# Making the memory keys and values inside the token stage of a hybrid encoder layer

## The edit

`memory_kv` is no longer a phase. Its steps are put at the head of `token_pass`: after the first tile's mixer output is turned and split, TensorE turns the memory tokens and makes keys and values, in the banks of the token stage, and only then starts the first output projection. The load of the first four slices of `w_out` is issued by the token stage itself, ahead of the other four. ScalarE and VectorE split the first four slices of `w_out` one at a time between the heads of keys, and the other four after them; the query weights are split after the values are taken. The temporary tiles lie in the space of weights that are written later, and the first `add_x` now comes after the split of the query weights. The body of `memory_kv`, shown above, is taken out of the file; its lines in the diff are left out here.

```diff
-def token_pass(nc, a, k, s, out, mkT, mv, aff, w):
+def token_pass(nc, a, k, s, out, mkT, mv, mt, w_kv, aff, w):
 
 
 
@@ -1354,13 +1257,18 @@
     MC = MEM // P
     LAST = TILES - 1
     with Phase(nc, "token") as p:
+        oh, ol = (p.sb(n, [P, MEM_HEADS, P], F32R) for n in ("oh", "ol"))
+        hh, hl = (p.sb(n, [P, KD, P], F32R) for n in ("hh", "hl"))
+        wqh, wql = (p.sb(n, [P, KD, MEM_W], F32R) for n in ("wqh", "wql"))
+        with Phase(nc, "memory") as lent:
+            mT, trash = lent.sb("mT", [P, KD, MEM]), lent.sb("trash", [P, D])
+            k_raw, k_sq, k_root = (lent.sb(n, [P, MEM_HEADS, MEM]) for n in ("k_raw", "k_sq", "k_root"))
+        wmh, wml = (p.sb(n, [P, MEM_HEADS, D], F32R) for n in ("wmh", "wml"))
         woh, wol = (p.sb(n, [P, KM, D], F32R) for n in ("woh", "wol"))
-        wqh, wql = (p.sb(n, [P, KD, MEM_W], F32R) for n in ("wqh", "wql"))
-        wmh, wml = (p.sb(n, [P, MEM_HEADS, D], F32R) for n in ("wmh", "wml"))
+        g_kv, gk, gq, gain, stat = (p.sb(n, shape) for n, shape in (
+            ("g_kv", [P, KD]), ("gk", [P, 1]), ("gq", [P, 1]), ("gain", [P, 1]), ("stat", [P, 3, MC])))
         mix, x1 = p.sb("mix", [P, D]), p.pair("x1", [P, D])
         mh, ml = (p.sb(n, [P, KM, P], F32R) for n in ("mh", "ml"))
-        hh, hl = (p.sb(n, [P, KD, P], F32R) for n in ("hh", "hl"))
-        oh, ol = (p.sb(n, [P, MEM_HEADS, P], F32R) for n in ("oh", "ol"))
         x2, h3 = p.sb("x2", [P, D]), p.sb("h3", [P, D])
         h3T = p.pair("h3T", [P, KD, P])
         w_r, b_r, g_m = p.sb("w_r", [P, KD, EXPERTS]), p.sb("b_r", [P, EXPERTS]), p.sb("g_m", [P, KD])
@@ -1382,7 +1290,13 @@
         psc = [p.ps(f"psc{u}", [P, 2, MEM]) for u in range(PAIRS)]
         po = p.ps("po", [P, MEM_HEADS, P])
 
+        pk, pss, pv = [x[:, 0, :] for x in psc], [x[:, 0:MEM] for x in acc[0:2]], [acc[2][:], po[:].rearrange("p h q -> p (h q)")]
+        pmT = [x[:, 0:MEM] for x in pt]
         x_in, wo_in, wm_in = p.pair_of_sems("x_in"), p.sem("wo_in"), p.sem("wm_in")
+        w_first, gains_in, gain_ready, m_ssq, m_ms, m_rstd, m_scaled, m_turned, mT_ready = (
+            p.sem(n) for n in ("w_first", "gains_in", "gain_ready", "m_ssq", "m_ms", "m_rstd", "m_scaled", "m_turned", "mT_ready"))
+        k_done, k_squared, raw_ready, k_ssq, root_ready, inv_ready, k_ready, v_done, v_ready = (
+            p.sem(n) for n in ("k_done", "k_squared", "raw_ready", "k_ssq", "root_ready", "inv_ready", "k_ready", "v_done", "v_ready"))
         mix_in, wq_in, gm_in, router_in, g_in, x2_out, h3_out = (
             p.sem(n) for n in ("mix_in", "wq_in", "gm_in", "router_in", "g_in", "x2_out", "h3_out"))
         wo_high, wo_low, wq_high, wq_low, wm_high, wm_low = (
@@ -1413,6 +1327,10 @@
                 sp.dma_start(mix[:], s["mix"][n + 1]).then_inc(mix_in, 16)
 
             load_mix(0)
+            sp.dma_start(g_kv[:], a["mem_kv_norm_g"][0].rearrange("(k p) -> p k", p=P)).then_inc(gains_in, 16)
+            sp.dma_start(gk[:], a["mem_k_norm_g"].rearrange("o d -> d o")).then_inc(gains_in, 16)
+            sp.dma_start(gq[:], a["mem_q_norm_g"].rearrange("o d -> d o")).then_inc(gains_in, 16)
+            sp.dma_start(w[:], a["w_out"][0][0:4 * P].rearrange("(r p) n -> p r n", p=P)).then_inc(w_first, 16)
             for c in range(4, KM):
                 sp.dma_start(staged[c - 4], a["w_out"][0][c * P:(c + 1) * P]).then_inc(wo_in, 16)
             sp.dma_start(g_m[:], a["norm_mem_g"][0].rearrange("(k p) -> p k", p=P)).then_inc(gm_in, 16)
@@ -1449,6 +1367,10 @@
             pool.memset(half4[:], -0.5).then_inc(half_set, 1)
             pool.wait_ge(half_set, 1)
 
+            for j in range(MC):
+                pool.wait_ge(m_ms, j + 1)
+                pool.tensor_tensor(stat[:, 2, j:j + 1], stat[:, 1, j:j + 1], k["half"][:], ALU.pow).then_inc(m_rstd, 1)
+
             def normalise(n, u):
                 pool.wait_ge(rtot_ready, 2 * n + u + 1)
                 pool.tensor_tensor(pr[:, 2 * u:2 * u + 2], pr[:, 2 * u:2 * u + 2],
@@ -1488,6 +1410,8 @@
                 pe.wait_ge(ml_ready, 2 * n + 2)
                 if half == 0 and n >= 2:
                     pe.wait_ge(x2_ready, 2 * (n - 2) + 2)
+                if n == 0:
+                    pe.wait_ge(root_ready, MEM_HEADS)
                 if half == 1:
                     pe.wait_ge(qs_ready, n)
                 for c in range(KM):
@@ -1520,12 +1444,16 @@
             def turn_queries(n):
                 pe.wait_ge(qs_ready, n + 1)
                 pe.wait_ge(ol_ready, n)
+                if n == 0:
+                    pe.wait_ge(v_ready, MC)
                 for h in range(MEM_HEADS):
                     mm = pe.transpose(po[:, h, :], qs[:, h * P:(h + 1) * P], k["ident"][:])
                 mm.then_inc(q_turned, 1)
 
             def scores(n):
                 pe.wait_ge(qT_ready, n + 1)
+                if n == 0:
+                    pe.wait_ge(k_ready, MEM_HEADS)
                 for u in range(PAIRS):
                     if n >= 1:
                         pe.wait_ge(exped, 2 * (n - 1) + u + 1)
@@ -1589,7 +1517,36 @@
                     mm = pe.matmul(acc[2][:, 0:EXPERTS], h3T[n % 2][:, c, :], w_r[:, c, :], start=(c == 0), stop=(c == KD - 1))
                 mm.then_inc(logits_done, 1)
 
+            def sum_squares(h):
+                pe.wait_ge(k_squared, h + 1)
+                if h >= 2:
+                    pe.wait_ge(root_ready, h - 1)
+                pe.matmul(pss[h % 2], k["ones"][:], k_sq[:, h], start=True, stop=True).then_inc(k_ssq, 1)
+
             turn_mix(0)
+            pe.wait_ge(ml_ready, 2)
+            pe.wait_ge(m_scaled, MC)
+            for c in range(KD):
+                if c >= 2:
+                    pe.wait_ge(mT_ready, c - 1)
+                for j in range(MC):
+                    mm = pe.transpose(pmT[c % 2][:, j * P:(j + 1) * P], mt[:, j, c * P:(c + 1) * P], k["ident"][:])
+                mm.then_inc(m_turned, 1)
+            pe.wait_ge(mT_ready, KD)
+            for h in range(MEM_HEADS):
+                if h >= 2:
+                    pe.wait_ge(raw_ready, h - 1)
+                for c in range(KD):
+                    mm = pe.matmul(pk[h % 2], w_kv[:, c, h * P:(h + 1) * P], mT[:, c, :], start=(c == 0), stop=(c == KD - 1))
+                mm.then_inc(k_done, 1)
+                if h >= 1:
+                    sum_squares(h - 1)
+            for j in range(MC):
+                for c in range(KD):
+                    mm = pe.matmul(pv[j], mT[:, c, j * P:(j + 1) * P], w_kv[:, c, MEM_W:2 * MEM_W], start=(c == 0), stop=(c == KD - 1))
+                mm.then_inc(v_done, 1)
+                if j == 0:
+                    sum_squares(MEM_HEADS - 1)
             for n in range(LAST + 3):
                 if n <= LAST:
                     project_out(n, 0)
@@ -1621,6 +1578,7 @@
         @block.scalar
         def _(act):
             def high_out(c):
+                act.wait_ge(w_first, 16)
                 if c >= 4:
                     act.wait_ge(wo_in, 16 * (KM - 4))
                 act.activation(woh[:, c, :], w[:, c] if c < 4 else staged[c - 4], ACT.Copy).then_inc(wo_high, 1)
@@ -1683,11 +1641,30 @@
                     act.wait_ge(h3_turned, 2 * n + q + 1)
                     act.activation(h3T[n % 2][:, 4 * q:4 * q + 4, :], pt[q][:].rearrange("p (j q) -> p j q", j=4), ACT.Copy).then_inc(h3T_ready, 1)
 
-            for c in range(4):
-                high_out(c)
+            for j in range(MC):
+                act.wait_ge(m_rstd, j + 1)
+                act.activation(mt[:, j], mt[:, j], ACT.Copy, scale=stat[:, 2, j:j + 1]).then_inc(m_scaled, 1)
             high_mix(0)
+            act.wait_ge(gains_in, 48)
+            for c in range(KD):
+                act.wait_ge(m_turned, c + 1)
+                act.activation(mT[:, c, :], pmT[c % 2], ACT.Copy, scale=g_kv[:, c:c + 1]).then_inc(mT_ready, 1)
+            for h in range(MEM_HEADS):
+                high_out(h)
+                act.wait_ge(k_done, h + 1)
+                act.activation(k_sq[:, h], pk[h % 2], ACT.Square).then_inc(k_squared, 1)
+                act.activation(k_raw[:, h], pk[h % 2], ACT.Copy).then_inc(raw_ready, 1)
+                if h >= 1:
+                    act.wait_ge(k_ssq, h)
+                    act.activation(k_root[:, h - 1], pss[(h - 1) % 2], ACT.Sqrt, bias=k["eps"][:], scale=1.0 / MEM_DIM).then_inc(root_ready, 1)
             for c in range(4, KM):
                 high_out(c)
+            act.wait_ge(v_done, 1)
+            act.activation(mv[:, 0], pv[0], ACT.Copy).then_inc(v_ready, 1)
+            act.wait_ge(k_ssq, MEM_HEADS)
+            act.activation(k_root[:, MEM_HEADS - 1], pss[(MEM_HEADS - 1) % 2], ACT.Sqrt, bias=k["eps"][:], scale=1.0 / MEM_DIM).then_inc(root_ready, 1)
+            act.wait_ge(v_done, MC)
+            act.activation(mv[:, 1], pv[1], ACT.Copy).then_inc(v_ready, 1)
             act.wait_ge(gm_in, 16)
             act.wait_ge(wq_in, 16)
             for c in range(KD):
@@ -1704,6 +1681,7 @@
```

(30 more changed lines are left out.)

## What the kernel has to compute

```python
def rmsnorm(x, g):
    y = x * lax.rsqrt(jnp.mean(x * x, axis=-1, keepdims=True) + EPS)
    return y * g
...
def memory_cross_attention(h, memn, w_q, w_kv, q_g, k_g, w_o):
    q = rmsnorm((h @ w_q).reshape(B, S, 4, 128), q_g)      # h: (1, 2048, 1024)
    k, v = jnp.split(memn @ w_kv, 2, axis=-1)              # memn: (1, 256, 1024), w_kv: (1024, 1024)
    k = rmsnorm(k.reshape(B, M, 4, 128), k_g)
    v = v.reshape(B, M, 4, 128)
    s = jnp.einsum('bshd,bmhd->bhsm', q, k) * (128 ** -0.5)
    p = jax.nn.softmax(s, axis=-1)
    o = jnp.einsum('bhsm,bmhd->bshd', p, v).reshape(B, S, 512)
    return o @ w_o
...
    x = x + parallel_head_group_mixer(...)                 # ends with (1024 columns) @ w_out
    x = x + memory_cross_attention(rmsnorm(x, norm_mem_g), rmsnorm(mem, mem_kv_norm_g), ...)
```

## Where the time went without the edit

| What | Value |
|---|---|
| Time, median of 3 runs | 2798.02 us |
| The profiled execution: its time, its span | 2793.16 us, 2791.4 us |
| Granted TensorE clock, mean of the span | 0.966 of full speed |
| PE busy in the span | 2586.3 us (93%) |
| DVE, ACT busy in the span | 1370.4 us (49%), 1093.9 us (39%) |
| Last matmuls of the mixer end, first scores of tile 0 start | 966.8 us, 1062.2 us |
| PE busy, granted clock, 1013 to 1032 us | 12.0 of 19 us, 0.73 |
| PE busy, granted clock, 1044 to 1056 us | 5.8 of 12 us, 0.57 |
| PE busy, granted clock, 1072 to 1192 us | 117.1 of 120 us, 1.00 |
| One slice of `w_out`: high part, low part | 1.06 us on ACT, 1.23 us on DVE |
| Matmuls of one head of keys at full clock, its reciprocal | 3.62 us on PE, 1.75 us on DVE |

### One profiled run, no edit

The page is one execution under the profiler, slowest core; times in us unless marked ns, Lnnn a source line. Parts: engine busy times, 40 slices in busy tenths (PEclk is TensorE's granted clock), DMA queues, the critical chain, the costliest instruction groups (busy, mean ns, idle before and its releaser), DMA issues. The chain is left out here.

```text
span 2791.4 us, 43659 instructions
## 1 busy us (share of the span) xinstructions
PE 2586.3 (93%) x17109; PEld 2304.4 (83%) x17109; DVE 1370.4 (49%) x2623; ACT 1093.9 (39%) x2144; POOL 327.9 (12%) x429
## 2 busy tenths in 40 slices
PE   7999999957999878999999379999999999999997
PEld 5887799946888757888888369999999999999996
DVE  5535610035666634333333565555555555555553
ACT  5533211124666533333232134444444444444442
POOL 2000000012333301111111100000000000000000
PEclk9999999979999989999999679999999999999999
DMA  5212111157767441211111336666666666666662
GB/s 170 88 63 66 60 58 61 47 149 205 184 170 180 120 149 46 84 68 61 61 61 61 113 122 211 211 212 206 204 210 211 206 203 206 204 207 204 204 208 65
DMA packets 295232, 392.16 MB, mean 140 GB/s; under 512 B 24192, under 2 KB 236160, under 8 KB 295040
## 3 DMA queue, kind: packets, MB, share of 16 engines
q1 hardware_dynamic: 285824, 355.96, 40.2%
q0 software_dynamic: 9216, 33.56, 4.7%
HBM read 324.19 MB, written 65.27 MB: 140 GB/s over the span
## 5 line engine op out<-in xcount | busy, mean ns | idle before, releaser
L2208 PE MATMUL moe_pg<-moe_xh,moe_guh 128*128 128x256 f32 x2048 | 582.9, 285 | 4.5 <-DVE moe_xl L2296 4.5
L2208 PE MATMUL moe_pg<-moe_xl,moe_guh 128*128 128x256 f32 x2048 | 580.4, 283 | 0.0
L2208 PE MATMUL moe_pg<-moe_xh,moe_gul 128*128 128x256 f32 x2048 | 580.3, 283 | 0.0
L2208 PEld LDWEIGHTS moe_pg<-moe_xh,moe_guh 128*128 128x128 f32 x2048 | 393.4, 192 | 14.4 <-DVE moe_xl L2296 11.2
L2208 PEld LDWEIGHTS moe_pg<-moe_xl,moe_guh 128*128 128x128 f32 x2048 | 393.6, 192 | 3.2
L2208 PEld LDWEIGHTS moe_pg<-moe_xh,moe_gul 128*128 128x128 f32 x2048 | 393.5, 192 | 0.0
L2285 DVE TENSOR_TENSOR moe_gul<-lists_gu,moe_guh 128x2048 fp32r<-128x2048 f32 x128 | 293.4, 2292 | 180.6 <-ACT moe_guh L2233 180.6
L2233 ACT ACTIVATE moe_guh<-lists_gu 128x2048 fp32r<-128x2048 f32 x128 | 243.2, 1900 | 59.9 <-PEq L2165 59.9
L2255 ACT ACTIVATE moe_gs<-moe_pg 128x256 f32<-128x256 f32 x128 | 49.0, 383 | 527.7 <-PE moe_pg L2208 527.7
L2195 PE MATMUL moe_py<-moe_wdh,moe_hh 128*128 128x512 f32 x512 | 205.9, 402 | 0.0
L2195 PE MATMUL moe_py<-moe_wdl,moe_hh 128*128 128x512 f32 x512 | 200.1, 391 | 0.0
(11 more groups left out here) (402 smaller groups left out, 5274.9 us busy)
## 6 DMA issues: line engine op xcount, KB each, us to landing
lists_gu<-in_w_exp_gate SPq DMA_DIRECT2D x64, 1024.0 KB, 5.1
lists_gu<-in_w_exp_up SPq DMA_DIRECT2D x64, 1024.0 KB, 7.7
lists_wd<-in_w_exp_down SPq DMA_DIRECT2D x64, 1024.0 KB, 4.9
proj_w<-in_w_in SPq DMA_DIRECT2D x11, 1024.0 KB, 6.1
scratch_wide<-proj_wide SPq DMA_DIRECT2D x64, 128.0 KB, 1.7
mix_qk<-scratch_qkT SPq DMA_DIRECT2D x16, 512.0 KB, 3.8
mix_nm<-scratch_negM SPq DMA_DIRECT2D x32, 256.0 KB, 6.5
mix_ei<-scratch_eiT SPq DMA_DIRECT2D x32, 256.0 KB, 7.1
```

The costliest lines, as they stand in the source:

```text
L2208: mm = pe.matmul(pg[f % 2][:, q, :], w[f % RING][:, q, c, :], x[b][:, c, :], start=(c == 0 and n == 0), stop=(c == KD - 1 and n == 2))
```

## Timing with the edit

Faster: a run takes 0.77% less time than it did.

The changed kernel takes 2776.51 us (median of four runs, 2774.34 to 2781.47), the kernel before 2798.70 us beside it (four runs, 2797.51 to 2799.54): a ratio of 0.9923 with a 95% interval of 0.9911 to 0.9936, or 22.2 us less. The profiled execution took 2777.1 us with a span of 2775.4 us, where that of before took 2793.16 us with 2791.4 us: these two are 16.1 us apart.

The account below looks back on a forecast made before the run. The head was taken as bound by a barrier, a load and the split weights before PE can work unbroken. The terms put the first query at 1035.3 instead of 1054.05, 18.8 us less: 2779.0 us, range 2776.4 to 2783.0.

Parts of the forecast that it names:

- the splits fit between the heads: In the memory's key heads: a head takes PE 3.6 us, and DVE 1.23 + 1.75 + 0.5, so weight splits fit.
- 62.1 us to the first query: Head, from the stage's first issue at 973.2 to the first query matmul at 1035.3, instead of 1054.05.
- The first mixer tile ahead of the memory: Start of the head: load, turn and split take 7.4 us, so the memory's turns start at 980.6 instead of 978.5.
- First memory turn to the projection: Memory part of the head: 39.0 us from first turn to last value matmul, so the values end at 1019.6.
- The 48 projection matmuls: First output projection: follows the values without a wait at 0.244 us each, 11.7 us, to 1031.3.
- From there to the queries: End of the head: adding x takes 0.7 us, the queries start 3.3 us after the turn at 1032.0, at 1035.3.
- up to 1 us: Head: possible extra gain from turns and splits on a PE that did not stand idle.
- stay as they are: Steady tiles behind the head: bound by PE and unchanged.

## Looking back

### Why the prediction came true in time, and where it missed

The prediction gave 2779.0 us (2776.4 to 2783.0) for what measured 2776.5 us, 0.1 us above the lower end, and said faster. The mechanism was right for the head; that the time agrees this closely is in part luck, as two misses of opposite sign cancel in part (the last paragraph of this section).

**The main cause.** The splits of the output weights, and the loads of the query, memory output and router's weights that wait for them, stood between the values and the first queries, and now lie mostly under the memory matmuls: the load of the query weights is issued at 1007.90, ahead of most of the value matmuls, and their split runs under the first projection (1021.53 to 1028.87). From the first issue of the stage to the first query matmul the changed kernel takes 59.5 us, the kernel before 80.9 us. With the eight splits of the output weights put behind the values, in the changed kernel and with nothing else changed, it takes 75.6 us: 16.0 of the 21.3 us. The other 5.3 us are what the merged phase wins even so: the second barrier and start, the mixer tile's load and turn ahead of the memory's instead of behind it, the earlier load of the last four output slices, the first addition of x behind the split of the query weights, and the new order of the sums of squares. No run takes these apart, except that the order is worth 1.1 us by the traces.

**How the 16 us come about.** They are a chain of loads. The query weights go into the buffer of the first output weights, and the memory output weights and the router's follow on the same queue once all eight slices are split. VectorE waited for the last of them, the router's 8 KB bias, before its first tile, though it needs it two tiles later:

```profile
DVE token_x L1731 <- DMA token_b_r<-in_b_router: 9.7, 1, 9.7
```

That row is from the waits of the kernel before (who waited for whom, total, times, longest). With this wait alone moved to where the bias is first used, the kernel before gets to its queries in 74.6 us, 6.3 us sooner, 5.8 of them behind its first projection matmul. This bias took 7.4 us to land behind 2 MB of memory output weights. The Trainium skill says in "DMA: Bandwidth & Descriptors", Queues, rings and completion order, that each DMA engine consumes the descriptors of such a queue in ring order; this trace agrees: the bias was issued last, at 1036.71, and landed last, at 1044.1, behind the last of the memory output weights and the router's weights (1036.24, 7.6 us to landing). In the changed kernel the bias is asked for 41.0 us into the stage (1017.00) and lands 6.5 us later, as VectorE starts the low parts of the query weights (1023.48); PE, in the middle of its projection, waits for neither. The prediction named the splits and loads but not this wait. How the 16 us divide between this wait and the later loads and splits, no run shows; an estimate is some 5 us for the wait, as with the splits behind the values the low parts of the query weights start 5.6 us after the high parts, and 0.8 us after them where the wait is moved. The prediction said that the splits fit between the heads, which they do, but that they lie there and not behind the keys matters only through this wait: with the splits behind the keys the queries come 3.6 us later, and with the wait moved too they come 15.10 us after the first projection matmul, as in the changed kernel.

**The terms of the sum.** Predicted were 62.1 us to the first query (973.2 to 1035.3), measured 59.5. The first mixer tile ahead of the memory: 7.4 predicted, 7.27 measured. First memory turn to the projection: 39.0 predicted, 37.17 measured; this is the term that was off. Of the 1.84 us, 0.57 are that the 39.0, taken from the trace of the kernel before, run to the end of the last value matmul, while the next may start before it ends (1020.43 against the end at 1021.00); 1.09 are the sums of squares and roots in their new order (0.87 us against 1.96 from the third sum to the values and around the fourth); 0.18 are the clock in the first two heads. The 48 projection matmuls: 11.7 predicted, 11.60 measured. From there to the queries: 4.0 predicted, 3.50 measured, within the "up to 1 us" that was allowed for a PE that did not stand idle: the granted clock is 1.00 in the whole stretch from the projection to the queries, 0.75 in that of the kernel before, and the second turn of x1 takes 0.66 us, not 1.11. The Trainium skill ("TensorE: Matmul & The Clock Gate", Part 1) says that the throttled state is the default and that activity releases it; the windows agree, 0.50 in the stretch with 2.0 us of matmuls in 7.3, and 1.00 where PE was busy 13.9 of 15.1 us.

**The step that failed.** The prediction said that the steady tiles "stay as they are". They do not: a tile takes 32.28 us instead of 31.96, 4.4 us over the stage, since five small tiles (68 bytes of each partition together) were allocated ahead of the mixer output's high and low parts and shifted them. With those five allocated last and nothing else changed a tile takes 31.96 us again, and the matmul that had taken 394 ns takes 389, as in the kernel before. So a fifth of what the head wins is given back behind it.

**What stays open.** By the two profiled executions the change is worth 16.1 us, by the medians 22.2 us. The kernel before took 2797.5 us or more in all four timed runs beside the changed one but 2793.2 us in its profiled execution, and its median in a later set was 2793.58 us (2791.35 to 2799.14, seven runs); the start of the stage scatters by 4.5 us between traces of the same mixer code, and the work behind the last tile by 3.1 us. The head's 21.3 us less the tiles' 4.4 us give 16.9 us. The two misses of the prediction, 2.6 us too little for the head and 4.4 us too little for the tiles, would together put the time 1.8 us above the predicted 2779.0 us; it was measured 2.5 us below. The profiles do not explain that difference of 4.3 us. Without it the time would have been 2780.8 us, within the range as well, but only because the two misses cancel in part.

### What to carry to other kernels

When a phase waits for loads and weight splits, list the whole chain, buffer by buffer and in the order of the queue, and look for the last load in it that somebody waits for too early: one moved wait was worth some 6 us here, and it decided whether the place of the splits mattered. Work that needs no input of the stage makes good shade for such a chain, and it need not be interleaved finely if no early wait hangs on it. After any change of the allocation compare the period of the steady loop, since nothing in the order of work shows what a shifted operand costs.

### What the runs showed of the hardware

- A matmul of 128x512 float32 took 394 ns instead of 389 (median of one kind in one tile), and followed its predecessor by 0.233 us instead of 0.227, only because small tiles allocated ahead had shifted its stationary operand; its weight loads kept 188 ns. Of the three projections of a tile only this one has its stationary operand behind the small tiles and only this one slowed. A shifted stationary operand does not slow every matmul: the transposes of the shifted x1 kept a median of 273 ns each, the router's matmuls of 128x16 one of 263 ns. That the shift is the cause is shown by the changed kernel with the small tiles allocated last, where both numbers are those of before; how many bytes it takes was not tried. The Trainium skill ("SBUF — State Buffer", Operand start alignment) asks for a multiple of the element size and calls this legality, not speed; here operands that the program may use differ in speed by where they start.
- The moment at which the granted clock rises in the first two key heads moved the same matmuls between 8.52 and 9.88 us in runs with the same or nearly the same code ahead. A difference under some 1.4 us across such a stretch says nothing about the order of work: with the last sum of squares put back before the values the memory part took 36.3 us instead of 37.2, though that order is the slower one by 0.3 us where it acts.
